# A hybrid decoder step on one core: row-wise final states, regrouped projection, interleaved mix, filled attention with threshold steps on GpSimd

## The chip, the cores and the metric
The kernel runs on one core of a Trainium2 chip. The core has TensorE (PE, the matrix engine; its weight loads are shown as PEld), VectorE (DVE), ScalarE (ACT), GpSimd (POOL) and SyncE (SP, which here issues most transfers), and 16 DMA engines. The metric is the device time of one execution in microseconds (us). A granted clock of 1.0 in the profile is TensorE at 2.4 GHz, 0.5 is 1.2 GHz.

## The reference
One layer of a decoder for a prompt of 4096 tokens and 8 samples of 4 tokens (width 1024), all in float32. Cut to what matters here:

```
h = rms_norm(x) * (1 + scale1) + shift1
q,k,v,iq,ik,iw,xr,yg = split(h @ w_in)        # 512,128,128,256,32,8,512,512 columns
scores = sum_h iw * relu(iq . ik)             # indexer, keys s <= t only
idx = top_k(scores, 256)                      # per query
attn = softmax(q . k[idx]) @ v[idx]
rnn, conv_new, h_last = rglru(conv(xr), yg)   # recurrence over time; final states are outputs
x += gate1 * (concat(rms_norm(attn), rms_norm(rnn)) @ w_out)
h = rms_norm(x) * (1 + scale2) + shift2
x += gate2 * moe(h)                           # top-1 of 4 groups, top-2 of 8 experts
```

Outputs are the two y arrays, k, v and indexer k of both groups, and the final states: the last three conv inputs (3 x 512 for the prompt, 24 x 512 for the samples) and the last hidden state (1 x 512 and 8 x 512).

## The kernel before
The program is a row of phases with a barrier of all engines between them: conditioning, projection (`phase_project`), attention of the prompt (`phase_attend`), attention of the samples, mix and router (`phase_mix`), dispatch, experts, combine. A token tile has 128 rows; there are 33 (the last holds the 32 sample tokens).

**Projection.** For each tile PE transposes the normed rows (pTh, L566), multiplies 1064 columns in token-major form (ptm, L583) in three groups of 512, 512 and 40 columns, and 1024 columns of the recurrent branch in channel-major form (pcm, L607). A float32 matmul is two instructions on PE. DVE does rotary, convolution and scan, ACT the copies out of PSUM and the gates. The final states lie with channels along the partitions. After the last tile SP writes them with 21 transfers whose destination is transposed, element by element (L299 to L305).

**Attention.** The tiles are worked in the order 0, 1, 2, 4, ..., 30, 31, 29, ..., 3. A planner in Python lays the work of all tiles out in 681 beats, which every engine runs through in the same order: `qk` (logits L886, one unit is 512 keys of a pair of heads), `dot` and `wsum` (indexer scores L897, L907), `raw`, `find` (the search for the 256th largest score), `mask`, `exp`, `turn` (transposes L917), `evac`, `pv` (values L928), `unload`, `norm`. Three tiles are in work at once. The search takes 33 passes of bisection per tile. In a pass DVE counts the scores over the threshold in the first part of the row (L989) and ACT in the rest (L798); then DVE joins the two counts and moves the threshold with three operations on one column (`decide`, L1029, L1031, L1032). The next pass of both engines waits for that (semaphore `thr`). The planner splits each row by the load of the two engines, and charges DVE 0.7 us a pass for overhead. `decide` stands on DVE before its reads of the logits (L1071) when its own part of the count is the longer, else after the first of them. GpSimd only builds the head weights (L785), once a tile. PE waits for DVE to have read the previous logits (`ttr`) before it writes new ones, and for ACT to have read the previous dots (`relu`) before the next dots.

**Mix.** A loop over tiles, unrolled by two (`body(st, par)`), in which each engine handles several tiles at different steps. On PE a step is: two halves of the output projection (aT and rT with w, four groups of eight 512-wide instructions, L1324, L1328), transposes of h2 of the tile before (L1335), transposes of attn of the next (L1343), router logits (L1350, 36 columns), sum of squares of rnn (L1357, 1 column), and the ranks of the experts' tokens (L1364, L1365). The logits wait for ACT's copy of the transposes just made.

## Time and profile before
| | us |
|---|---|
| three timed runs, lowest, median, highest | 8017.85, 8036.21, 8036.22 |
| profiled execution, its own time | 8007.34 |
| its span from first to last instruction | 8005.7 |
| mean granted clock of TensorE | 0.848 |
| PE busy over the span | 6342.1 (79%) |
| DVE busy | 4547.1 (57%) |
| ACT busy | 4238.9 (53%) |
| POOL busy | 871.2 (11%) |

Busy times of engines overlap and can't be added. A row of groups gives busy time and mean time of one instruction, then the idle time of its engine just before it and what ended that idle time. Matmuls are pipelined: each is shown longer than the distance to the next, so the starts of groups tell the pace.

### The profile page before, as it was taken

How to read it: one execution, taken by the hardware profiler on the slowest of the kernel's cores; microseconds unless marked ns; L12 is line 12 of the kernel's file. 1: busy time of each engine (PE TensorE's matmuls, PEld its weight loads, DVE VectorE, ACT ScalarE, POOL GpSimd, SP SyncE). 2: the span in 40 equal slices, each digit the busy share in tenths (PEclk: the TensorE clock that was granted, in tenths of full speed). 3: DMA queues.
4: the chain of work that ended last, by engine and by line, in shares of the span. 5: the costliest groups of instructions: out<-in, count | busy, mean ns of one | idle time of the engine just before them, and what ended most of it. 6: DMA issues, size and time to landing. Idle time of an engine off the chain costs nothing. (4 is left out here: it accounts for less than half of the span.)

```text
span 8005.7 us, 105501 instructions
## 1 busy us (share of the span) xinstructions
PE 6342.1 (79%) x35632; PEld 3835.5 (48%) x35632; DVE 4547.1 (57%) x12446; ACT 4238.9 (53%) x6107; POOL 871.2 (11%) x1464
## 2 busy tenths in 40 slices
PE   7999993678788888888888877747999569999940
PEld 2777772233333333344444444436555256677630
DVE  1555552877777877788878877853555401001025
ACT  1555551577877877888888877512333112122224
POOL 0111110000000000000000000000111233333334
PEclk9999996567787878889989888867888689999975
DMA  5121116000000000000000000024322178888877
GB/s 195 43 44 44 44 39 15 11 7 7 7 4 4 6 4 4 3 6 4 6 4 6 6 6 8 9 90 152 101 94 94 43 248 335 322 336 338 319 259 247
DMA packets 317008, 703.61 MB, mean 88 GB/s; under 512 B 139022, under 2 KB 185102, under 8 KB 275849
## 3 DMA queue, kind: packets, MB, share of 16 engines
q0 software_dynamic: 71520, 432.08, 14.6%
q1 hardware_dynamic: 243972, 257.29, 11.3%
q10 hardware_dynamic: 1094, 8.85, 0.3%
q8 instruction: 236, 3.87, 0.2%
q14 instruction: 186, 1.52, 0.1%
HBM read 559.43 MB, written 138.83 MB: 87 GB/s over the span
## 5 line engine op out<-in xcount | busy, mean ns | idle before, releaser
L798 ACT ACTIVATE at_junk<-at_key,at_thr 128x1024 int8<-128x1024 int16 (+56 forms) x858 | 1225.1, 1428 | 376.6 <-DVE at_thr L1032 335.7
L989 DVE TENSOR_SCALAR_CACHE_REDUCE at_junk<-at_key,at_thr 128x384 int8<-128x384 f32 (+51 forms) x990 | 1301.9, 1315 | 47.0 <-DVE at_runs L1054 1.5
L886 PE MATMUL at_pS<-keep_KT,at_q 64*128 64x512 f32 (+3 forms) x2304 | 736.5, 722 | 337.7 <-DVE at_mx L1071 337.1
L897 PE MATMUL at_pD<-keep_IKT,at_iq 32*128 32x512 f32 (+3 forms) x2272 | 742.8, 736 | 169.0 <-ACT at_relu L822 168.1
L917 PEld LDWEIGHTS at_pT<-keep_ident,at_sm 128*128 128x128 f32 x4224 | 545.4, 162 | 599.5 <-issue 586.6
L917 PE MATMUL at_pT<-keep_ident,at_sm 128*128 128x128 f32 x4224 | 701.4, 317 | 74.6 <-issue 54.7
L1071 DVE CUSTOM_DVE_ANT_0 at_sm<-at_pS,at_drop 128x512 f32<-128x512 f32 (+3 forms) x1152 | 697.7, 643 | 98.4 <-PE at_pS L886 96.1
L928 PE MATMUL at_pO<-at_pt_sb,keep_V 128*64 128x128 f32 x8448 | 660.3, 302 | 8.3 <-DVE at_oT L1084 4.5
L847 ACT ACTIVATE at_pt_sb<-at_pT 128x1024 f32<-128x1024 f32 (+3 forms) x576 | 546.4, 949 | 206.2 <-PE at_pT L917 205.3
L822 ACT ACTIVATE at_relu<-at_pD 128x1024 f32<-128x1024 f32 (+3 forms) x568 | 538.4, 948 | 160.6 <-PE at_pD L897 159.8
L2050 DVE TENSOR_TENSOR ex_gu<-ex_pg,ex_sg 128x256 f32<-128x256 f32 x98 | 41.6, 425 | 988.0 <-ACT ex_sg L2032 988.0
L928 PEld LDWEIGHTS at_pO<-at_pt_sb,keep_V 128*64 128x64 f32 x8448 | 508.6, 150 | 169.5 <-issue 160.8
L583 PE MATMUL pj_ptm<-keep_w_in,pj_hT 128*128 128x512 f32 (+1 forms) x1584 | 515.9, 488 | 0.0
L897 PEld LDWEIGHTS at_pD<-keep_IKT,at_iq 32*128 32x128 f32 x2272 | 201.6, 216 | 612.9 <-issue 326.8
L607 PE MATMUL pj_pcm<-pj_hT,keep_w_in 128*128 128x128 f32 x4224 | 477.1, 275 | 0.0
L607 PEld LDWEIGHTS pj_pcm<-pj_hT,keep_w_in 128*128 128x128 f32 x4224 | 474.3, 192 | 0.0
L837 ACT ACTIVATE at_sm<-at_sm,at_negm 128x512 f32<-128x512 f32 (+24 forms) x256 | 431.0, 1684 | 62.5 <-DVE at_negm L1078 62.5
L1997 PE MATMUL ex_pg<-ex_wg,ex_xT 128*128 128x256 f32 x1568 | 380.9, 398 | 88.5 <-DMA ex_wu<-in_exp_w_up,ex_wi 84.6
L886 PEld LDWEIGHTS at_pS<-keep_KT,at_q 64*128 64x128 f32 x2304 | 204.2, 217 | 466.1 <-DVE at_mx L1071 393.3
L785 POOL TENSOR_TENSOR at_bigw<-at_sel,at_wcol 128x256 f32<-128x256 f32 x30 | 18.5, 617 | 3700.6 <-PE at_pW L907 3571.0
L2032 ACT ACTIVATE ex_sg<-ex_pg 128x256 f32<-128x256 f32 x98 | 37.6, 384 | 703.6 <-PE ex_pu L1997 703.6
L583 PEld LDWEIGHTS pj_ptm<-keep_w_in,pj_hT 128*128 128x128 f32 x1584 | 262.6, 191 | 253.1 <-issue 253.1
(417 smaller groups left out, 9811.5 us busy)
## 6 DMA issues: line engine op xcount, KB each, us to landing
scratch_ys<-ex_y SPq DMA_DIRECT2D x98, 512.0 KB, 2.7
scratch_x<-mx_x SPq DMA_DIRECT2D x33, 512.0 KB, 6.4
scratch_h<-mx_h SPq DMA_DIRECT2D x33, 512.0 KB, 2.7
cb_x<-scratch_x SPq DMA_DIRECT2D x33, 512.0 KB, 4.5
pj_x<-in_x_prompt SPq DMA_DIRECT2D x32, 512.0 KB, 3.3
mx_x<-in_x_prompt SPq DMA_DIRECT2D x32, 512.0 KB
out_y_prompt<-cb_out SPq DMA_DIRECT2D x32, 512.0 KB, 3.3
scratch_qT<-pj_qT SPq DMA_DIRECT2D x33, 384.0 KB, 2.5
```

What stands on the lines that cost most here:

```text
L583: last = e.matmul(ptm[:, n, 0:hi - lo], hT[:, t % 2, k, :], w[:, k, lo:hi], start=k == 0, stop=k == DC - 1)
L607: last = e.matmul(pcm[:, c // RC, c % RC, :], w[:, k, C_XR + c * P:C_XR + (c + 1) * P], hT[:, t % 2, k, :], start=k == 0, stop=k == DC - 1)
L798: e.activation(junk[:, at], src[:, at], ACT.Sign, bias=bias, scale=-1.0, accum_out=cA[:, :]).then_inc(s["cnt"], 1)
L822: e.activation(r[:, n % 3, :, 0:w], pD[:, :, 0:w], ACT.Relu).then_inc(s["relu"], 1)
L837: last = e.activation(row, row, ACT.Exp, bias=negm[:, n % 2, kv:kv + 1], scale=-1.0, accum_out=den[:, n % 8, kv, 0:1])
L847: e.activation(PTs[:, m % 2, :, 0:w], pT[:, :, 0:w], ACT.Copy).then_inc(s["evac"], 1)
L886: last = e.matmul(pS[:, kv, 0:w], Q[rows, t % 2, p, :], KT[rows, c * CUT:c * CUT + w], start=True, stop=True)
L897: last = e.matmul(pD[:, k, 0:w], IQ[rows, t % 2, hh, :, :].rearrange("p g n -> p (g n)"), IKT[rows, c * CUT:c * CUT + w], start=True, stop ...
L917: last = e.transpose(pT[:, kv, j:j + P], sm[:, kv, at + j:at + j + P], ident)
L928: last = e.matmul(pO[HD * kv:HD * kv + HD, 0:P], V[:, k, HD * kv:HD * kv + HD], PTs[:, m % 2, kv, j:j + P], start=k == 0, stop=k == TILE[t])
L989: ch.then(e.tensor_scalar(junk[:, at], src[:, at], value, None, ALU.is_ge, ALU.add, accum_out=cD[:, :]))
L1071: e.tensor_tensor_reduce(sm[:, kv, at:at + w], pS[:, kv, 0:w], drop[:, t % 2, c * CUT:c * CUT + w], -HD ** -0.5, -NEG, ALU.add, ALU.min, m ...
```

## The change
Final states: DVE copies the states into one buffer, channels along the partitions and 36 state rows side by side, PE transposes it, ACT copies it out, and SP writes four transfers of whole rows. Projection: the three column groups become 355, 355 and 354. Attention: for tiles with at least four chunks of keys (`guided`, 20 tiles) GpSimd decides after each pass, DVE's count raises a semaphore `found`, the planner charges 0.2 for 0.7 us, and PE runs matmuls without a reader (`keep_busy`) before the dots of a beat, as many columns as bring its planned time to 70% of the beat. Mix: every engine's step is reordered; the wide groups are mixed with narrow instructions, the sum of squares moves to the tile's own step, and logits, router and ranks to one step later.

```diff
-                e.dma_start(S["rglru_prompt"][0:1, :].rearrange("o (c p) -> p (o c)", p=P), hlast[:, :]).then_inc(s["last"], 16)
-                for c in range(RC):
-                    at = slice(c * P, (c + 1) * P)
-                    e.dma_start(S["conv_prompt"][:, at].rearrange("j p -> p j"), xr[:, (PT - 1) % 2, c, P:P + 3]).then_inc(s["last"], 16)
...
+                e.wait_ge(s["endS"], 1)
+                at = 0
+                for name, n in (("rglru_prompt", 1), ("conv_prompt", 3), ("rglru_sample", NS), ("conv_sample", 3 * NS)):
+                    e.dma_start(S[name], endT[at:at + n, :]).then_inc(s["last"], 16)
+                    at += n
...
-                        for n, (lo, hi) in enumerate(((0, 512), (512, 1024), (1024, C_XR))):
+                        for n, (lo, hi) in enumerate(((0, TM), (TM, 2 * TM), (2 * TM, C_XR))):
...
+        guided = lambda t: CH(t) >= 4
...
-            v += 0.7 * len(passes)
+            v += sum(0.2 if guided(t) else 0.7 for t, i in passes)
...
+            counts = sum(L(t) for t, i in passes) * VECTOR * SCALAR / (VECTOR + SCALAR)
+            fills.append(int(max(0.0, FILL * max((v + a) / 2 + counts, 1.6 * len(passes)) - pe) / ARRAY))
...
+                def decide(t, i):
+                    n_act = L(t) - splits[t, i]
+                    e.wait_ge(s["cnt"], counted(t, i + 1 if i < 16 else i + 2))
+                    ch.ready()
...
+                    step = float(1 << (15 - i % 16))
+                    ch.link(e.tensor_scalar(kk[:, :], cA[:, :], 0.5, (2 * TOPK - 0.5 - n_act) / 2, ALU.mult, ALU.add))
+                    e.wait_ge(s["found"], found(t, i) + 1)
+                    ch.link(e.tensor_scalar(dlt[:, :], cD[:, :], kk[:, :], step, ALU.is_ge, ALU.mult))
+                    moved = e.tensor_scalar(thr[:, :], dlt[:, :], thr[:, :], -max(step / 2, 1.0), ALU.add, ALU.add)
...
+                def keep_busy(columns, dotted):
+                    if columns < 32:
+                        return
+                    wait(e, s["relu"], dotted)
+                    for at in range(0, columns, CUT):
+                        e.matmul(pD[:, 0, 0:min(CUT, columns - at)], ident, KT[:, 0:min(CUT, columns - at)], start=True, stop=True)
...
                     sums = list(beat.get("wsum", []))
+                    keep_busy(columns, dotted)
...
+                        e.wait_ge(s["aT"], t + 1)
+                        wait(e, s["ua"], 2 * t)
+                        e.wait_ge(s["sqr"], t + 1)
+                        wait(e, s["ssb"], t)
+                        for c in range(RC):
+                            last = e.matmul(pab[:, 0, :], aT[:, c, :], w[:, c, 0:CUT], start=c == 0, stop=c == RC - 1)
+                            if c == RC - 1:
+                                last.then_inc(s["aa"], 1)
+                            last = e.matmul(pss[:, :], sqr[:, c, :], one[:, :], start=c == 0, stop=c == RC - 1)
...
+                    for c in range(RC):
+                        logit(c)
+                        if here:
+                            last = e.matmul(pab[:, 1, :], rT[:, par, c, :], w[:, RC + c, 0:CUT], start=c == 0, stop=c == RC - 1)
```

The second half of the projection is interleaved with the other four logit matmuls and with the rank matmuls in the same way.

## Rows read from the trace of the kernel before
**Rows 1.** Busy time by stage: stretch, length, engines with counts, granted clock, DMA share, GB/s
```profile
128.00:1263.00 1135.00, 1103.59 (x6864) 849.56 (x6864) 597.35 (x1752) 584.89 (x1315) 132.59 (x200) 0.98 0.15 43
1263.00:1371.00 108.00, 0.00 (x0) 0.00 (x0) 0.00 (x0) 0.00 (x0) 0.00 (x0) 0.50 1.04 2
1371.00:5234.00 3863.00, 3101.08 (x19655) 1529.18 (x19655) 3053.79 (x8363) 2995.94 (x3740) 18.46 (x30) 0.82 0.02 6
...
5590.00:6325.00 735.00, 681.31 (x2344) 381.72 (x2342) 416.12 (x1538) 221.67 (x424) 94.64 (x291) 0.88 0.28 92
```
**Rows 2.** Instructions in order of time, end of projection: start, duration, engine, line, operation
```profile
1262.63 0.29 DVE L490 SCALAR_TENSOR_TENSOR pj_y<-pj_h,pj_g 128x128 f32<-128x128 f32 x1
...
1335.67 8.94 SPq L305 DMA_DIRECT2D out_conv_sample<-pj_xw  x3
1370.81 0.36 SPq L747 DMA_DIRECT2D at_causal<-in_causal_tab  x1
```
**Rows 3.** DMA issues: count, size, median us from issue to landing
```profile
out_conv_sample<-pj_xw SPq DMA_DIRECT2D x12, 4.0 KB, 24.7
```
**Rows 4.** Waits of the DMA queue, 1200 to 1420 us: total, times, longest
```profile
SPq L249 <- DMA out_conv_sample<-pj_xw: 18.2, 1, 18.2
```
**Rows 5.** Order of time, projection: weight loads of the 40-wide group
```profile
1226.09 1.75 PEld L583 LDWEIGHTS pj_ptm<-keep_w_in,pj_hT 128*128 128x128 f32 x15 [0.24 <-issue]
```
**Rows 6.** Order of time, mix, ACT: the same instruction thirteen tiles apart
```profile
5612.38 1.02 ACT L1295 ACTIVATE mx_hT<-mx_pTh 128x1024 f32<-128x1024 f32 x1 [3.62 <-PE mx_pTh L1335]
...
5900.77 1.02 ACT L1295 ACTIVATE mx_hT<-mx_pTh 128x1024 f32<-128x1024 f32 x1 [3.13 <-PE mx_pTh L1335]
```
**Rows 7.** Order of time, mix, PE: the projection's groups of one tile
```profile
5905.97 5.12 PE L1324 MATMUL mx_pab<-mx_w,mx_aT 128*128 128x512 f32 x8
5910.92 3.60 PE L1328 MATMUL mx_pab<-mx_w,mx_rnnT 128*128 128x512 f32 x8
5914.36 3.60 PE L1324 MATMUL mx_pab<-mx_w,mx_aT 128*128 128x512 f32 x8
```
**Rows 8.** Groups of instructions in attention: busy, mean ns, idle before and its releasers
```profile
L798 ACT ACTIVATE at_junk<-at_key,at_thr 128x1024 int8<-128x1024 int16 (+56 forms) x858 | 1225.1, 1428 | 376.6 <-DVE at_thr L1032 335.7 <-DVE at_key L1009 22.9 <-DVE at_thr L1040 13.2
L886 PE MATMUL at_pS<-keep_KT,at_q 64*128 64x512 f32 (+3 forms) x2304 | 736.5, 722 | 337.7 <-DVE at_mx L1071 337.1
L847 ACT ACTIVATE at_pt_sb<-at_pT 128x1024 f32<-128x1024 f32 (+3 forms) x576 | 546.4, 949 | 206.2 <-PE at_pT L917 205.3
L822 ACT ACTIVATE at_relu<-at_pD 128x1024 f32<-128x1024 f32 (+3 forms) x568 | 538.4, 948 | 160.6 <-PE at_pD L897 159.8
L1031 DVE TENSOR_SCALAR at_delta<-at_cnt_dve,at_kk 128x1 f32<-128x1 f32 x832 | 178.3, 214 | 29.5
L1032 DVE SCALAR_TENSOR_TENSOR at_thr<-at_delta,at_thr 128x1 f32<-128x1 f32 x960 | 155.4, 162 | 32.7
L1029 DVE TENSOR_SCALAR at_kk<-at_cnt_act 128x1 f32<-128x1 f32 x832 | 125.6, 151 | 190.1 <-ACT at_junk L798 186.8
L1054 DVE TENSOR_TENSOR_SCAN at_runs<-at_mark,at_runs 128x1024 bf16<-128x1024 bf16 (+7 forms) x48 | 90.3, 1882 | 0.6 <-issue 0.2
```
**Rows 9.** Order of time, mix, one DVE and three GpSimd operations
```profile
5902.54 1.23 DVE L1445 TENSOR_TENSOR mx_x<-mx_x,mx_u 128x1024 f32<-128x1024 f32 x1
5903.48 0.33 POOL L97 TENSOR_TENSOR mx_rs<-mx_ss,keep_norm_k 128x1 f32<-128x1 f32 x1 [19.03 <-ACT mx_sqa L1307]
...
5905.03 0.19 POOL L97 TENSOR_TENSOR mx_rs<-mx_ss,keep_norm_k 128x1 f32<-128x1 f32 x1 [0.31 <-DVE mx_ss L1450]
5905.30 0.19 POOL L98 TENSOR_TENSOR mx_rs<-mx_rs,keep_norm_k 128x1 f32<-128x1 f32 x1
```
**Rows 10.** Order of time, attention, PE: first unit of a beat and of the next
```profile
3824.09 1.13 PE L886 MATMUL at_pS<-keep_KT,at_q 64*128 64x512 f32 x4
...
3829.25 1.13 PE L886 MATMUL at_pS<-keep_KT,at_q 64*128 64x512 f32 x4
```
**Rows 11.** Busy time of the stretch of attention from 3500 to 4000
```profile
3500.00:4000.00 500.00, 428.85 (x3060) 222.82 (x3062) 417.63 (x957) 431.24 (x445) 1.85 (x3) 0.92 0.02 4
```

More of the change, by code:

```diff
@@ L1114, in _ @@
                         find(t, what, i)
-                        early = what == "pass" and VECTOR * splits[t, i] > SCALAR * (L(t) - splits[t, i])
+                        early = what == "pass" and not guided(t) and VECTOR * splits[t, i] > SCALAR * (L(t) - splits[t, i])
                         if early:
@@ L1120, in _ @@
                         del left[:2]
-                        if what == "pass" and not early:
+                        if what == "pass" and not guided(t) and not early:
                             decide(t, i)
@@ L1316, in body, with logit @@
                 def body(st, par):
+                    here, logits, ranks = valid(st), valid(st - 2), valid(st - 3)
+                    def logit(k):
+                        if logits:
+                            last = e.matmul(plg[:, :], hT[:, k, :], wr[:, k, :], start=k == 0, stop=k == DC - 1)
+                            if k == DC - 1:
+                                last.then_inc(s["lg"], 1)
                     t = st
-                    if valid(t):
+                    if here:
@@ L1344, in body @@
                         last.then_inc(s["Ta"], 1)
+                    t = st
+                    if here:
+                        wait(e, s["ua"], 2 * t + 1)
+                    for c in range(RC):
+                        logit(RC + c)
+                        if here:
+                            last = e.matmul(pab[:, 0, :], aT[:, c, :], w[:, c, CUT:D], start=c == 0, stop=c == RC - 1)
+                    if here:
+                        last.then_inc(s["aa"], 1)
                     t = st - 1
@@ L1346, in body @@
                     if valid(t):
[L1347 to L1348 removed]
+                        e.wait_ge(s["h2"], t + 1)
+                        wait(e, s["hT"], t)
                         for k in range(DC):
[L1350 to L1358 removed]
@@ L1359, in body @@
-                    t = st - 2
-                    if valid(t):
+                            last = e.transpose(pTh[:, k, :], h2[:, 1 - par, k * P:(k + 1) * P], ident)
+                        last.then_inc(s["Th"], 1)
+                    t = st
+                    if here:
+                        wait(e, s["u"], 2 * t + 1)
+                        for c in range(2):
+                            e.matmul(pab[:, 1, :], rT[:, par, c, :], w[:, RC + c, CUT:D], start=c == 0, stop=False)
+                    t = st - 3
@@ L1365, in body @@
+                    if ranks:
                         e.matmul(prk[:, 1, :], ones[:, :], both, start=True, stop=True).then_inc(s["rk"], 1)
+                    if here:
+                        e.matmul(pab[:, 1, :], rT[:, par, 3, :], w[:, RC + 3, CUT:D], start=False, stop=True).then_inc(s["ab"], 1)
                 steps(e, body)
@@ L1424, in body @@
                         e.tensor_tensor(E[:, q, 2, :, :], E[:, q, 0, :, :], E[:, q, 1, :, :], ALU.add).then_inc(s["choice"], 1)
+                    t = st
+                    if valid(t):
+                        e.wait_ge(s["rsb"], t + 1)
+                        joined(0)
+                    t = st - 1
+                    if valid(t):
+                        q = 1 - par
+                        tab = sa if isinstance(t, int) and t == PT else pr
+                        if not isinstance(t, int) or t >= 2:
+                            pair(e, "st", t - 2, q, 2)
+                        wait(e, s["Th"], t - 1)
+                        e.wait_ge(s["xn"], t + 1)
+                        e.tensor_tensor(h2[:, q, :], xn[:, :], tab[:, 1, :], ALU.mult).then_inc(s["hmul"], 1)
+                        e.wait_ge(s["hmul"], t + 1)
+                        e.tensor_tensor(h2[:, q, :], h2[:, q, :], tab[:, 2, :], ALU.add).then_inc(s["h2"], 1)
+                    t = st - 3
+                    if valid(t):
+                        q = 1 - par
                         e.wait_ge(s["ex"], t + 1)
```

224 lines of the change are left out of this document (129 added, 95 removed).

## The prediction
> **What bounds the kernel now.** I read the page's head and its slices first, then one table of busy time by stage. The span of the profiled execution is 8005.7 us and its own time 8007.3 us; the three timed runs have a median of 8036.2 us, 0.36% more. All differences below are taken from the profiled execution and then put on the median. The stage table [rows 1] shows what the reader must keep apart. The projection (128 to 1263 us) has TensorE (PE) busy 97% at a granted clock of 0.98: it is PE-bound. Then come 108 us in which no compute engine does anything. Attention takes 3863 us with VectorE (DVE) at 79%, ScalarE (ACT) at 78% and PE at 80%, but PE at a granted clock of 0.82: a coupled pipeline with no engine full. The mix (5590 to 6325) has PE at 93% at 0.88. The sample part, experts and combine are not touched by the change. I don't use the chain that ended last: it covers only the last stage.
>
> **Final states as rows.** DVE writes the last y at 1262.63 + 0.29 = 1262.9 us; SP then issues 21 transfers to the state outputs, the last three of them over 8.9 us to 1344.6, waits 18.2 us for their landing [rows 4], which makes 1362.8, and attention's first transfer is issued at 1370.8 [rows 2]. The median time to landing of the conv_sample pieces is 24.7 us [rows 3]; the 108 us move 2 GB/s with the DMA engines reported full [rows 1], so it is the number of elements, not bytes. The 8 us from 1362.8 to 1370.8 are the barrier into attention and stay. The change puts in this tail four small DVE copies, each 0.2 to 0.3 us (the 128x128 operation at 1262.63 took 0.29 [rows 2]), four 128-wide transposes (0.5 us), one copy of 4x128 columns on ACT (0.6 us), and four transfers of whole 2 KB rows, 36 runs in all for 21 times 128 and more; I give them 3 us, with 25 us, the landing of a conv_sample piece today [rows 3], as the far end. Six us in place of 100: **-94 us**, between -72 and -97. PE is at 1.2 GHz there, which may double half a microsecond.
>
> **Projection in thirds.** Column groups of 512, 512 and 40 become 355, 355 and 354. A 512-wide instruction (two per matmul) takes 3.43/8 = 0.43 us at full clock [rows 7]; of the 16 instructions of the 40-wide group 15 take 1.75 us, so 0.117 each, set by their weight loads [rows 5]. One tile now: 32 x 0.43 + 16 x 0.117 = 15.6 us. After: columns cost 0.43/512 us, so 48 x 0.298 = 14.3 us. 1.3 us for each of 33 tiles = **-42 us**, since PE is 97% busy over the stage [rows 1]. Bounds: -36 (something else shows) to -46. ACT copies the same 1064 columns in another cut and is 52% busy in the stage (585 of 1135 us [rows 1]), so it hides this.
>
> **Mix.** The period is (5900.77 - 5612.38)/13 = 22.2 us [rows 6]. In one tile, four groups of eight 512-wide matmul instructions start 3.43 us apart, but the first takes 4.95 us (5905.97 to 5910.92) after PE had stood for hT and the rank step [rows 7]. The reordered body has at full clock 4 x 3.43 = 13.7, and 40 narrow instructions (12 transposes, 16 for the logits, 8 for the sum of squares, 4 for the ranks) at 0.117 [rows 5], 4.7: 18.4 us. I take 19.0 with half a microsecond of waits. Do the inputs arrive? h2 of the tile before is the late one: from the end of the previous PE step, joined, gate, residual and two table operations on DVE (four of them 1.23, as L1445 [rows 9], and 0.75), square and scale on ACT (1.25 + 1.15) and three GpSimd steps (1.1): 9.2 us, plus about 3.5 queued behind the rank, router and joined work on DVE. PE asks for it after 13.6 us. The loads now wait for the same x1 and have about 5 us until PE's transposes of the next tile: the thinnest cover of this stage. The router moves one tile later, so one more short step at the end (2 us, counted in the 19.0). (22.2 - 19.0) x 33 = **-105 us**. If the first group stays cold (+1.5 us a tile) it is -56.
> By the Trainium skill ("TensorE: Matmul & The Clock Gate", What happens when you issue a matmul) the queue pulls weight loads ahead of running matmuls. The narrow instructions of [rows 5] don't come closer than 0.117 us; taken as hiding all 24 narrow loads between wide matmuls it would be an estimate of 16 us a tile and about -190 us. One load ahead is what I assume, so each pair of narrow instructions still pays.
>
> **Attention, threshold step on GpSimd.** Guided tiles are those with at least four chunks: 20 tiles x 33 passes = 660. Each loses three DVE operations of 0.151, 0.214 and 0.162 us [rows 8]: 0.527 x 660 = 348 us of DVE. The planner knows (0.2 for 0.7 per pass) and moves counts: its own arithmetic gives DVE 1,223,776 columns for 1,049,536, so 174,240 x 1.042 ns = +182 us there and 174,240 x 0.834 ns = -145 us on ACT. DVE: 3054 - 348 + 182 = 2888 us; ACT 2851. GpSimd's own step: an operation of 128x1 is 0.19 us and a linked pair starts 0.27 apart [rows 9]; three linked ones some 0.85 us against 0.6 on DVE. In exchange the decision no longer waits in DVE's queue: DVE waited 187 us for ACT's counts and ACT 336 us for thresholds [rows 8], partly because the decision stood behind reads of PE's logits. In 345 of 501 beats (rounds of the planner's schedule) of these tiles there is one pass, and the other work of the beat covers 0.85 us. The head weights (0.62 us every 100 us) now share GpSimd's queue with the decisions; they are placed a beat early.
>
> **Attention, busy fill.** Before the dots of a beat PE now multiplies up to 70% of the planned beat: 262,850 columns in 344 beats; two instructions of 0.43 us for 512 columns [rows 7] make 1.67 ns a column, 438 us at full clock. Real work at full clock, by one beat that has all five kinds of work and runs from 3824.09 to 3829.25 [rows 10]: 5.16 us for 512 columns, of which the weighted sum (1.0) comes with every second unit only; 528 units of 4.66 make 2460 us. Together 2900 us. It fits under 3500 us (83%). What it buys: at granted clock 0.92 (3500 to 4000) DVE is 83.5% and ACT 86% busy [rows 11], against 79% and 78% at 0.82 over the stage [rows 1]. ACT waits 205 + 160 us for PE's results [rows 8].
> Sum: 2888 us of DVE work at a share of 82.5% is 3500 us, **-363 us**. Bounds: at 77% 3750 (-113), at 86% 3358 (-505). I take a value near the high-clock slice, one point lower as the fill stands in PE's way.
>
> **Forecast.** 94 + 42 + 105 + 363 = 604 us. 8007 - 604 = 7403 for a profiled execution, 8036 - 604 = **7432** on the median.
>
> **Rivals.**
> *A. Fill on the path (slower).* PE is in order; the fill stands before the dots and what follows. PE's idle time is now before logits (337 us [rows 8]) and before dots, that is before the fill's place, so fill may come on top rather than into it. Place: beats with fill; price 438 us at full clock, with the gain in DVE share lost. -94 - 42 - 105 + 438 = +197: 8233. It turns to slower once more than 241 us of fill is unhidden and nothing comes back. For: ACT reads dots last in its beat, PE is 80% busy. Against: the fill is sized below the beat, and full clock returns 3101 - 2460 = 641 us of PE time. 7%.
> *B. The decision gets late.* 0.3 us more for each of 660 passes on both engines' way (200 us) and GpSimd held up. The trace shows it: L97, 0.19 us when free, took 0.33 and ended at 5903.81, 0.04 after DVE's two-input operation had ended at 5903.77 [rows 9]. In attention DVE has such operations, the scans alone 1.9 us each [rows 8]; a decision met by one waits a microsecond, for some 100 passes 100 us, mostly on ACT. Attention then gains about 100: 341 in all, 7695. Against: while DVE scans, its own next count is behind it anyway. 15%.
> By the Trainium skill ("SBUF — State Buffer", Who interferes with whom) a DVE instruction with two SBUF inputs and a GpSimd instruction that reads SBUF shut each other out for the whole instruction. The row agrees.
> *C. The fill only pays for itself.* Clock up, waits as now: half of DVE's 348 us, 165 us net: 406 in all, 7630. For: part of the low share comes from passes chained in dense beats, not from PE. 18%.
> *D. Everything fits.* Attention -505, mix -150: 791, 7245. 12%.
>
> **Chances.** Forecast 48%, B 15, C 18, D 12, A 7. Range 7220 to 7700: it takes in B, C and D. Faster by over 0.3% (24 us, about what can be told from no change) 92%, same 1%, slower 7%.
>
> **What would show it.** The gap after the projection under 20 us; its tile period 32.0; attention's granted clock above 0.93 and DVE share 80 to 85%; ACT's waits for thresholds now named for GpSimd and shorter than 336 us in total; mix period 18.5 to 19.5 at 0.97 or more. Wrong: waits of ACT for dots (now 160 us) doubled means A; a clock still below 0.88 in attention means that the fill does not do its work.

## The result, and the profile after

The changed kernel takes 7813.8 us (median of four runs, 7805.2 to 7837.3) against 8027.0 us for the kernel before on the same chip: a ratio of 0.974, 95% interval 0.9713 to 0.9768. I had forecast 7432, with a range of 7220 to 7700. The sign was right, but 214 us were gained of 604 (8036 - 7432), and the time is outside the range; 214 is what the medians give, the two profiled executions differ by 191. The profiled execution has a span of 7814.2 us and a granted clock of 0.904 (before 0.848).

The busy time by stage answers to [rows 1]. The first row is the projection, the second the gap behind it, the third attention from its first transfer to the sample's first, the fourth most of the mix (cut as in [rows 1]), the fifth the stretch of [rows 11]. In each row the engines stand in the order PE, PEld, DVE, ACT, POOL.

```profile
128.00:1226.00 1098.00, 1066.74 (x6864) 890.82 (x6864) 596.84 (x1753) 584.42 (x1315) 132.41 (x200) 0.98 0.16 44
1226.00:1239.00 13.00, 1.04 (x4) 0.45 (x4) 0.43 (x4) 0.59 (x1) 0.00 (x0) 0.50 0.06 11
1239.00:5094.00 3855.00, 3353.81 (x21040) 1663.85 (x21040) 2906.95 (x6324) 2858.29 (x3740) 673.81 (x2070) 0.91 0.02 6
5430.00:6141.00 711.00, 626.27 (x2376) 355.13 (x2376) 416.82 (x1551) 221.72 (x429) 91.20 (x297) 0.96 0.30 97
3500.00:4000.00 500.00, 455.12 (x3155) 237.27 (x3155) 391.59 (x672) 408.17 (x449) 93.91 (x299) 0.94 0.02 5
```

From the two traces, each stage measured between the same two instructions (the mix here from its first transfer to the first of the dispatch behind it):

| Stage | before, us | after, us | difference | forecast |
|---|---|---|---|---|
| projection, to the end of its last y | 1262.9 | 1225.9 | -37 | -42 |
| gap to attention's first transfer | 107.9 | 13.0 | -95 | -94 |
| attention, to the sample's first transfer | 3871.3 | 3855.5 | **-16** | **-363** |
| sample, to the mix's first transfer | 304.8 | 309.8 | +5 | 0 |
| mix | 787.1 | 737.2 | -50 | -105 |

Attention is where the gain is missing, and the third row shows in what form. The work went as the sum said: DVE 3054 to 2907 us (forecast 2888), ACT 2996 to 2858 (2851), the clock 0.82 to 0.91 (forecast above 0.93). The time did not follow: DVE is now busy 75% instead of 79%, while I had divided by 82.5%. The stretch from 3500 to 4000, whose 83.5% I had leaned on, is at 78% at a still higher clock.

The groups of instructions in attention (busy us, mean ns, idle before them and who ended it) answer to [rows 8]:

```profile
L1061 DVE TENSOR_SCALAR_CACHE_REDUCE at_junk<-at_key,at_thr 128x384 int8<-128x384 f32 (+52 forms) x990 | 1483.2, 1498 | 212.4 <-POOL at_thr L829 180.7 <-DVE at_key L1054 0.9 <-POOL at_thr L839 0.5
L860 ACT ACTIVATE at_junk<-at_key,at_thr 128x448 int8<-128x448 f32 (+48 forms) x858 | 1079.4, 1258 | 462.6 <-POOL at_thr L829 330.5 <-DVE at_thr L1111 88.6 <-DVE at_key L1088 25.2
L948 PE MATMUL at_pS<-keep_KT,at_q 64*128 64x512 f32 (+3 forms) x2304 | 659.4, 651 | 217.5 <-DVE at_mx L1152 216.3
L909 ACT ACTIVATE at_pt_sb<-at_pT 128x1024 f32<-128x1024 f32 (+3 forms) x575 | 544.8, 947 | 219.2 <-PE at_pT L979 218.3
L1004 PE MATMUL at_pD<-keep_KT,keep_ident 128*128 128x512 f32 (+26 forms) x1380 | 572.7, 540 | 77.5 <-ACT at_relu L884 77.0
L884 ACT ACTIVATE at_relu<-at_pD 128x1024 f32<-128x1024 f32 (+3 forms) x568 | 538.6, 948 | 225.3 <-PE at_pD L959 224.5
L828 POOL TENSOR_SCALAR at_delta<-at_cnt_dve,at_kk 128x1 f32<-128x1 f32 x640 | 248.8, 389 | 513.7 <-DVE at_junk L1061 488.5 <-POOL at_kk L826 1.8
L829 POOL TENSOR_SCALAR at_thr<-at_delta,at_thr 128x1 f32<-128x1 f32 x640 | 205.7, 321 | 60.0
L826 POOL TENSOR_SCALAR at_kk<-at_cnt_act 128x1 f32<-128x1 f32 x640 | 171.7, 268 | 1779.6 <-ACT at_junk L860 1748.9 <-DVE at_junk L1061 30.8
```

DVE's counts in the kernel before, for comparison:

```profile
L989 DVE TENSOR_SCALAR_CACHE_REDUCE at_junk<-at_key,at_thr 128x384 int8<-128x384 f32 (+51 forms) x990 | 1301.9, 1315 | 47.0 <-DVE at_runs L1054 1.5
```

The reader is to see that waits moved. ACT's waits for the threshold were 336 us and are 331 + 89. DVE had almost nothing to wait for at its count, since it made the threshold itself; now it waits 181 us there for GpSimd. That is about as long as the 187 us that DVE had waited before for ACT's counts, at the head of the decision ([rows 8], L1029): taking the decision away did not take the wait away. PE's wait before the logits fell from 337 to 216 us, but ACT's wait for the dots, which stand behind the fill in PE's order, rose from 160 to 225, and its wait for the transposes from 205 to 218. The first two are the fill's doing: without it (e1 below) they are 323 and 161.

One decision in order of time, for a pass in which ACT's count is the last: the end of that count, then three linked GpSimd operations and DVE's next count.

```profile
2014.38 0.19 ACT L860 ACTIVATION_READ_ACCUMULATOR at_junk<-at_key,at_thr 128x1 f32 x1
2014.65 0.19 POOL L826 TENSOR_SCALAR at_kk<-at_cnt_act 128x1 f32<-128x1 f32 x1 [6.15 <-ACT at_junk L860]
2014.94 0.30 POOL L828 TENSOR_SCALAR at_delta<-at_cnt_dve,at_kk 128x1 f32<-128x1 f32 x1
2015.33 0.30 POOL L829 TENSOR_SCALAR at_thr<-at_delta,at_thr 128x1 f32<-128x1 f32 x1
2015.66 2.41 DVE L1061 TENSOR_SCALAR_CACHE_REDUCE at_junk<-at_key,at_thr 128x2112 int8<-128x2112 f32 x1 [4.16 <-POOL at_thr L829]
```

ACT's count ends at 2014.57, DVE's next one starts 1.09 us later. The three operations themselves take 0.98 of these, where I had assumed 0.85. DVE stands still for 4.16 us, and only 1.09 of them are the decision.

Taken over all 640 decisions of GpSimd in the trace, the time from the end of the later of the two counts to the end of the write of the threshold is 687 us. With VectorE deciding, the same 640 passes have 579 us in the kernel before. So the new threshold comes 108 us later in sum, although it no longer stands in DVE's queue.

The gap behind the projection is as worked out (it answers to [rows 2]); four transfers stand where 21 stood:

```profile
1225.58 0.29 DVE L492 SCALAR_TENSOR_TENSOR pj_y<-pj_h,pj_g 128x128 f32<-128x128 f32 x1
1226.22 0.21 DVE L561 COPY pj_x<-pj_xw 128x96 f32<-128x96 f32 x1
1229.09 0.30 SPq L304 DMA_DIRECT2D out_conv_sample<-pj_xn  x1
1238.87 0.37 SPq L772 DMA_DIRECT2D at_causal<-in_causal_tab  x1
```

### The profile page after: what moved, and what is told of

It reads as the page before. It is cut to its first block and busy times, and to the rows that moved or that the text cites. A ratio compares the mean times of both kernels' runs of the same rounds, so it can differ in the third digit from the quotient of the medians.

```text
span 7814.2 us, 109614 instructions
## 1 busy us (share of the span) xinstructions
PE 6497.6 (83%) x37020; PEld 3983.7 (51%) x37020; DVE 4398.3 (56%) x10410; ACT 4098.3 (52%) x6108; POOL 1516.3 (19%) x3504
## 5 line engine op out<-in xcount | busy, mean ns | idle before, releaser
L1061 DVE TENSOR_SCALAR_CACHE_REDUCE at_junk<-at_key,at_thr 128x384 int8<-128x384 f32 (+52 forms) x990 | 1483.2, 1498 | 212.4 <-POOL at_thr L829 180.7
L860 ACT ACTIVATE at_junk<-at_key,at_thr 128x448 int8<-128x448 f32 (+48 forms) x858 | 1079.4, 1258 | 462.6 <-POOL at_thr L829 330.5
L948 PE MATMUL at_pS<-keep_KT,at_q 64*128 64x512 f32 (+3 forms) x2304 | 659.4, 651 | 217.5 <-DVE at_mx L1152 216.3
L959 PE MATMUL at_pD<-keep_IKT,at_iq 32*128 32x512 f32 (+3 forms) x2272 | 675.4, 673 | 39.9 <-ACT at_relu L884 39.2
L979 PE MATMUL at_pT<-keep_ident,at_sm 128*128 128x128 f32 x4224 | 646.1, 299 | 17.9 <-issue 9.5
L1004 PE MATMUL at_pD<-keep_KT,keep_ident 128*128 128x512 f32 (+26 forms) x1384 | 573.6, 539 | 77.5 <-ACT at_relu L884 77.0
L990 PE MATMUL at_pO<-at_pt_sb,keep_V 128*64 128x128 f32 x8448 | 614.7, 288 | 0.7 <-DVE at_oT L1165 0.7
L826 POOL TENSOR_SCALAR at_kk<-at_cnt_act 128x1 f32<-128x1 f32 x640 | 171.7, 268 | 1779.6 <-ACT at_junk L860 1748.9
L1004 PEld LDWEIGHTS at_pD<-keep_KT,keep_ident 128*128 128x128 f32 x1384 | 249.0, 200 | 475.5 <-issue 319.2
L591 PE MATMUL pj_ptm<-keep_w_in,pj_hT 128*128 128x355 f32 (+1 forms) x1584 | 479.7, 462 | 0.0
```

Source lines behind the costliest of these rows:

```text
L591: last = e.matmul(ptm[:, n, 0:hi - lo], hT[:, t % 2, k, :], w[:, k, lo:hi], start=k == 0, stop=k == DC - 1)
L860: e.activation(junk[:, at], src[:, at], ACT.Sign, bias=bias, scale=-1.0, accum_out=cA[:, :]).then_inc(s["cnt"], 1)
L948: last = e.matmul(pS[:, kv, 0:w], Q[rows, t % 2, p, :], KT[rows, c * CUT:c * CUT + w], start=True, stop=True)
L959: last = e.matmul(pD[:, k, 0:w], IQ[rows, t % 2, hh, :, :].rearrange("p g n -> p (g n)"), IKT[rows, c * CUT:c * CUT + w], start=True, stop ...
L979: last = e.transpose(pT[:, kv, j:j + P], sm[:, kv, at + j:at + j + P], ident)
L990: last = e.matmul(pO[HD * kv:HD * kv + HD, 0:P], V[:, k, HD * kv:HD * kv + HD], PTs[:, m % 2, kv, j:j + P], start=k == 0, stop=k == TILE[t])
```

## Experiments: the two parts of attention, one by one

All are edits of the changed kernel. Because the part from the mix on differs by up to 37 us between single profiled executions (e1's is the longest, most of it in experts and combine, which no edit touches), I give the attention stage of the profile beside the median. The medians come from several sets of runs. The kernel before, run beside each set, has 8027.0 us beside the changed kernel, 8021.5 beside e1 to e4, 8028.0 beside e5 to e8 and 8024.1 beside e9 to e12, so differences of a few microseconds between medians of different sets say nothing.

**e1: no fill.**

```diff
-        FILL = 0.7
+        FILL = 0.0
```


> The changed kernel (7813.8 us) without the extra products between the passes of attention; GpSimd still decides the passes, and head, tail, projection and mix stay as changed. Theory 1 (the fill stands on the path and eats what its clock gives): the attention stretch, 3855 us with the fill, becomes shorter without it, 3700 to 3780, in spite of a granted clock back near 0.85; the span falls to 7650 to 7740. Theory 2 (the fill is paid from idle time and its clock is worth 100 us or more; what the step lost is the late decision on GpSimd): the stretch grows to 3950 or more and the span to 7910 or more. Theory 3 (the fill only pays for itself): within 30 us of 7814.

**e2: VectorE decides all passes, fill kept.**

```diff
-        guided = lambda t: CH(t) >= 4
+        guided = lambda t: False
```

The edit does three things: DVE decides, the planner charges 0.7 again and so goes back to the old split of the counts, and because it sizes the fill by the same load, the fill grows (1602 instructions and 658 us over the whole stage, in place of 1384 and 574).

> The changed kernel with the decision of each pass on VectorE for all tiles (as before the change), the fill kept. Theory 1 (fill on the path, the move of the decision good): VectorE gets some 150 us of work back, span 7900 to 7960. Theory 2 (the decision on GpSimd comes late: 1.09 us behind ScalarE's count against about 0.6, on about 340 passes at the end of a chain that nothing covers): span 7650 to 7740, in spite of VectorE's added work. Theory 3 (one cancels the other): within 30 us of 7814.

**e3: both edits.**

```diff
-        FILL = 0.7
+        FILL = 0.0
...
-        guided = lambda t: CH(t) >= 4
+        guided = lambda t: False
```


> Neither fill nor GpSimd's decision in attention; head, tail, projection and mix as changed. By the sums of the three parts as the two traces show them (tail 95, projection 37, mix 50) the span is 8007 - 182 = 7825, whatever theory holds, if attention then is as it was before the change (3871 us from its first transfer to the sample's first). If attention's own loop was changed in another way that costs or saves, the span differs from 7825 by that; and with the other two runs it says whether the two parts of attention add up or stand in each other's way.

| Kernel | median of 4, us | profiled span | attention stage | clock |
|---|---|---|---|---|
| before | 8021.5 (7 runs) | 8005.7 | 3871.3 | 0.848 |
| changed | 7813.8 | 7814.2 | 3855.5 | 0.904 |
| e1, no fill | 7819.9 | 7829.8 | 3837.4 | 0.860 |
| e2, DVE decides | 7838.1 | 7842.7 | 3865.2 | 0.906 |
| e3, neither | 7844.9 | 7843.6 | 3882.9 | 0.856 |

Neither part was a loss and neither was much of a gain. The three parts outside attention make nearly all of it: 8021.5 - 7844.9 = 177 us, where the stages give 182. (e3's span is 7844 where 7825 was expected; 12 of these us are in attention.) The decision on GpSimd, with the split of the counts that goes with it, brings 25 us on the median without the fill (e3 to e1; no run of the one reaches into those of the other) and 24 with it (e2 to the changed kernel), but there the runs overlap (7811 to 7844 and 7805 to 7837) and the attention stage differs by 10. The fill brings 6 to 7, less than four runs can tell from nothing; within attention it gains 18 us where DVE decides and costs 18 where GpSimd does. Of 0.05 more granted clock nothing arrived that the median could show.

The start times of attention's stores show where. These are the fourth, tenth, twentieth and thirtieth of its 32 stores (start, duration, queue, line), in the changed kernel:

```profile
1529.51 0.36 SPq L790 DMA_DIRECT2D scratch_attn<-at_out  x1
2241.63 0.36 SPq L790 DMA_DIRECT2D scratch_attn<-at_out  x1
4037.53 0.36 SPq L790 DMA_DIRECT2D scratch_attn<-at_out  x1
5057.92 29.42 SPq L790 DMA_DIRECT2D scratch_attn<-at_out  x3
```

The same four in e1 (no fill):

```profile
1503.45 0.36 SPq L790 DMA_DIRECT2D scratch_attn<-at_out  x1
2216.52 0.36 SPq L790 DMA_DIRECT2D scratch_attn<-at_out  x1
4015.39 0.36 SPq L790 DMA_DIRECT2D scratch_attn<-at_out  x1
5036.71 29.42 SPq L790 DMA_DIRECT2D scratch_attn<-at_out  x3
```

In e2 (VectorE decides):

```profile
1526.80 0.36 SPq L790 DMA_DIRECT2D scratch_attn<-at_out  x1
2231.33 0.36 SPq L790 DMA_DIRECT2D scratch_attn<-at_out  x1
4012.74 0.36 SPq L790 DMA_DIRECT2D scratch_attn<-at_out  x1
5065.31 20.48 SPq L790 DMA_DIRECT2D scratch_attn<-at_out  x2
```

In e3 (neither):

```profile
1507.74 0.36 SPq L790 DMA_DIRECT2D scratch_attn<-at_out  x1
2215.34 0.36 SPq L790 DMA_DIRECT2D scratch_attn<-at_out  x1
4041.14 0.36 SPq L790 DMA_DIRECT2D scratch_attn<-at_out  x1
5085.91 0.34 SPq L790 DMA_DIRECT2D scratch_attn<-at_out  x1
```

From each stage's first transfer (1238.9, 1235.7, 1237.0 and 1239.9) the lengths are:

| | start to 4th | to 10th | to 20th | to 30th |
|---|---|---|---|---|
| changed | 291 | 712 | 1796 | 1020 |
| e1, no fill | 268 | 713 | 1799 | 1021 |
| e2, DVE decides | 290 | 705 | 1781 | 1053 |
| e3, neither | 268 | 708 | 1826 | 1045 |

Read down the columns. The fill costs 22 to 23 us before the fourth store, whoever decides. There the clock does rise, but the work slows down. The first 60 us in the changed kernel, by engine as above:

```profile
1240.00:1300.00 60.00, 50.62 (x183) 20.23 (x184) 29.34 (x136) 16.31 (x37) 1.80 (x3) 0.73 0.08 17
```

The same stretch in e1 (whose stage starts 3 us earlier):

```profile
1240.00:1300.00 60.00, 45.38 (x174) 16.24 (x176) 39.60 (x185) 20.77 (x48) 2.42 (x4) 0.50 0.10 21
```

Clock 0.73 against 0.50, and yet DVE gets through 29 us of work instead of 40 (39 if e1's stretch is taken 3 us earlier): rival A, on a small scale. In the third column GpSimd's decision alone gains 27 us over e3 and the fill alone 45, but both together 30. In the fourth column only GpSimd's decision gains (24 to 32 us), and the fill alone costs 8. So the fill does gain, in the large tiles and where DVE decides, and loses it again elsewhere.

The stretch of [rows 11] in e2, in order as above:

```profile
3500.00:4000.00 500.00, 454.92 (x3197) 239.93 (x3196) 413.82 (x974) 428.18 (x452) 1.85 (x3) 0.96 0.02 5
```

DVE has its old work here and is 83% busy at a clock of 0.96, the same share as the kernel before had at 0.92. More clock did not raise it.

## Experiments: what does attention answer to?

If the stage doesn't follow DVE's work divided by a share, what does it follow? I added a known amount in four places, one at a time. e5 and e6 change the time between the last count and the new threshold and give no other engine more or less work.

**e5: one more linked operation in the decision.**

```diff
                     ch.link(e.tensor_scalar(dlt[:, :], cD[:, :], kk[:, :], step, ALU.is_ge, ALU.mult))
+                    ch.link(e.tensor_scalar(dlt[:, :], dlt[:, :], 1.0, None, ALU.mult))
```


> The changed kernel with one more linked GpSimd operation of 128x1 in each decision (the step multiplied by one): nothing more on VectorE or ScalarE, 0.3 us more (a linked operation here is 0.27 to 0.4) between the last count and the new threshold, 640 times, 190 us in all. Theory L (attention is bound by the ring threshold, count, decision, threshold, and not by any engine's work): the span grows by 130 to 190 us, to 7945 to 8005. Theory E (it is bound by the work of VectorE and ScalarE, and the decision lies beside other work): under 60 us, 7814 to 7875. Theory S (the coupling of the engines' orders, each wait only moves to another place): in between, 60 to 120.

**e6: a decision of one operation.** It leaves out the comparison of the two counts with 256: the threshold always steps down, so attention keeps another set of keys. Both counts are still taken and waited for.

```diff
-                    ch.link(e.tensor_scalar(kk[:, :], cA[:, :], 0.5, (2 * TOPK - 0.5 - n_act) / 2, ALU.mult, ALU.add))
                     e.wait_ge(s["found"], found(t, i) + 1)
-                    ch.link(e.tensor_scalar(dlt[:, :], cD[:, :], kk[:, :], step, ALU.is_ge, ALU.mult))
-                    moved = e.tensor_scalar(thr[:, :], dlt[:, :], thr[:, :], -max(step / 2, 1.0), ALU.add, ALU.add)
+                    moved = e.tensor_scalar(thr[:, :], thr[:, :], -max(step / 2, 1.0), None, ALU.add)
```


> The changed kernel with the decision of the larger tiles cut to a single operation: the threshold always steps down, the two counts are taken and waited for but not used (this leaves out the search's comparison, so what attention keeps is another set; the number and shape of all other instructions stay). The path from ScalarE's count to the threshold goes from 1.09 to about 0.45 us, on 640 passes: 410 us less in the ring. Theory L: 280 to 400 us less, 7410 to 7530. Theory E: 0 to 60 less. Theory S: 100 to 200 less, 7610 to 7710.

**e7: more work on VectorE.**

```diff
...
                         done.then_inc(s["found"], 1)
+                        ch.ready()
+                        ch.then(e.memset(more[:, :], 0.0))
```


> The changed kernel with a memset of 128x256 on VectorE behind each of its counts in the larger tiles, 660 of some 0.15 to 0.3 us: 100 to 200 us of work more for VectorE, nothing in the ring of the threshold itself. Theory E (VectorE's work counts in full, since it is one of the two engines that share the counts): the span grows by the work added, 100 to 200. Theory L: under 40. Theory S: about half of it.

**e8: more work on ScalarE.**

```diff
...
+                    if guided(t):
+                        spent.append(1)
+                        wait(e, s["more"], len(spent) - 1)
+                        e.activation(more[:, :], causal[:, :], ACT.Copy).then_inc(s["more"], 1)
...
```


> The same on ScalarE: a copy of 128x128 behind each count in the larger tiles, 660 of about 0.2 to 0.25 us, 130 to 165 us of work. Theory E: the span grows by 100 or more. Theory L: under 40. Theory S: half. If ScalarE's slope is larger than VectorE's, ScalarE's order (its piece comes behind evacuation, raw scores and TensorE's products) is the later one in a beat, and the planner's move of counts to VectorE did not go far enough; if smaller, too far.

What was added, by its group (busy us, mean ns, idle before it). In e5:

```profile
L829 POOL TENSOR_SCALAR at_delta<-at_delta 128x1 f32<-128x1 f32 x640 | 146.6, 229 | 52.9
```

In e7:

```profile
L1065 DVE MEMSET at_more<- 128x256 f32 x660 | 179.5, 272 | 1.7
```

In e8:

```profile
L867 ACT ACTIVATE at_more<-at_causal 128x128 f32<-128x128 f32 x660 | 197.0, 298 | 0.0
```

| Kernel | what was changed | median | attention stage | time per us changed |
|---|---|---|---|---|
| e5 | decision +200 us (146.6 + 52.9, 640 times 0.31) | +86 | +85 | 0.43 |
| e6 | decision -376 us | -140 | -141 | 0.37 |
| e7 | DVE +180 us | +34 | +13 | 0.07 to 0.19 |
| e8 | ACT +197 us | +32 | +43 | 0.16 to 0.22 |

The 376 us of e6 are read from its trace in the same way as the 687 above: from the later count to the threshold it has 310 us over the 640 passes. Read so, e5 has 880, which is 194 us more and a slope of 0.44.

So none of my three theories holds alone. Attention does not answer to DVE's work (theory E: 1.0): 81 to 93% of each microsecond given to DVE vanishes in a wait. It answers most to the ring threshold, count, decision, threshold, and even there by less than half (0.37 to 0.44, up and down). By the stores the price of a longer decision depends on the tile. In e5 the fifth, tenth, fifteenth, twentieth and 25th stores start here:

```profile
1614.17 0.36 SPq L790 DMA_DIRECT2D scratch_attn<-at_out  x1
2269.77 0.36 SPq L790 DMA_DIRECT2D scratch_attn<-at_out  x1
3189.43 0.36 SPq L790 DMA_DIRECT2D scratch_attn<-at_out  x1
4091.95 0.36 SPq L790 DMA_DIRECT2D scratch_attn<-at_out  x1
4771.23 0.36 SPq L790 DMA_DIRECT2D scratch_attn<-at_out  x1
```

In the changed kernel they start at 1614.5, 2241.6, 3140.1, 4037.5 and 4686.5. Each interval holds 150 to 163 lengthened decisions, 47 to 51 us in all, and it grew by 28, 21, 5 and 30 us. The searches of the third interval are those of the largest tiles, mostly 23 to 31, with one pass in nearly every beat; the smaller tiles have more passes than beats, so that many a beat holds two one behind the other. That suggests that other work of the beat covers a longer decision in the largest tiles. But e6's decision, shortened by 376 us, takes 39, 37, 35 and 27 us off the same four intervals, and the largest tiles gain as much as the others. So their decision is not covered either; why they don't mind 0.31 us more is open, and no run changed the passes per beat alone.

**e9: GpSimd decides, the old split of the counts.**

```diff
-            v += sum(0.2 if guided(t) else 0.7 for t, i in passes)
+            v += sum(0.7 for t, i in passes)
```


> The changed kernel, GpSimd deciding, but with the planner's old charge of 0.7 us per decision on VectorE, so that the counts are split between VectorE and ScalarE as before the change: VectorE about 180 us less work, ScalarE about 145 us more. From the slopes measured so far (VectorE 34 us of time for 180 us of work, ScalarE 32 for 197): -34 + 24 = -10, so 7795 to 7825. If the ring of the threshold counts (both counts end at the same time only if the split follows the load of the beat), the worse balance costs more than that: 7840 or above. If ScalarE's count is the late one today, moving more to it costs 50 or more.

7820.6 us (7797.9 to 7832.9), attention 3849.0: no difference that four runs can tell. The groups show the planner's move undone (DVE's counts 1483.2 to 1301.8 us, ACT's 1079.4 to 1225.0), so it was worth nothing that shows, as two like slopes imply. The edit is not clean: with the larger charge the fill grows here too, to e2's 1602 instructions. For the same reason e9 and e2 differ in nothing but the engine that decides, and that alone is 3849.0 against 3865.2, 16 us of the stage in GpSimd's favour.

## Experiments: the mix

The mix's period is not 19.0 us. From the first to the last of ACT's 33 copies of the transposed h2 ([rows 6]) it is 20.2 us a tile on the mean, where the kernel before has 21.9. In order of time, TensorE in two tiles of the changed kernel, 20.06 us apart: it stands before its first logit product.

```profile
5805.64 0.41 PE L1411 MATMUL mx_plg<-mx_wr,mx_hT 128*128 128x36 f32 x2 [1.51 <-DVE mx_k L1522]
...
5825.70 0.38 PE L1411 MATMUL mx_plg<-mx_wr,mx_hT 128*128 128x36 f32 x2 [1.57 <-DVE mx_k L1522]
```

**e4: the logits are read first.**

```diff
...
+                    t = st - 3
+                    if valid(t):
+                        e.wait_ge(s["lg"], t + 1)
+                        e.tensor_tensor(lg[:, :], plg[:, :], rbias[:, :], ALU.add).then_inc(s["lgr"], 1)
...
-                        wait(e, s["gmax"], st - 2)
+                        wait(e, s["lgr"], st - 2)
```


> The changed kernel, with one edit in the mix: VectorE reads the logits of a tile first in its step (sum of product and bias), and the next tile's logit product waits for that read alone and not for the maximum behind it; the rank block of the tile four steps back comes after. Theory 1 (the 0.75 to 1.5 us that TensorE waits per tile for VectorE's maximum is why the period is 20.0 and not 19.0 us): period 19.0 to 19.3, span 7785 to 7795. Theory 2 (that wait only takes the place of a later one, as for the tile's load, or of the pair rhythm of 1.08 us itself): period 19.8 to 20.0, span 7805 to 7815.

7811.9 us against 7813.8, no change. The wait is gone, and another has its place, 20.2 us apart in e4's trace:

```profile
5807.52 0.66 PE L1442 MATMUL mx_pT<-keep_ident,mx_attn 128*128 128x128 f32 x4 [1.78 <-DMA mx_x<-in_x_prompt]
...
5827.71 0.66 PE L1442 MATMUL mx_pT<-keep_ident,mx_attn 128*128 128x128 f32 x4 [1.80 <-DMA mx_x<-in_x_prompt]
```

This is the cover that the prediction called the thinnest. SP issues the three loads 0.2 us behind VectorE's x1 of two tiles back, which ends 3.5 us behind TensorE's last product of the step (5817.1 and 5820.6 in e4's trace), though only the residual's buffer has to wait for it.

**e10: e4, and the residual's load on a semaphore of its own.**

```diff
-                        wait(e, s["x1"], t - 1)
...
                         e.dma_start(at_[:, q, :], rows(S["attn"], t)).then_inc(s[f"ld{q}"], 16)
...
+                        wait(e, s["x1"], t - 1)
-                        e.dma_start(x[:, q, :], src).then_inc(s[f"ld{q}"], 16)
+                        e.dma_start(x[:, q, :], src).then_inc(s[f"xl{q}"], 16)
...
+                        pair(e, "xl", t, par, 1)
```


> The earlier reading of the logits in the mix, and beside it the residual's load on a semaphore of its own: the loads of attention's rows and the recurrent part no longer wait for the x1 of two tiles back, only the residual's does. Theory (the mix's period of 20 us is a ring: x1, load, transposes, products, x1; taking VectorE's maximum out of TensorE's way only showed it as a wait of 1.8 us for the load): that wait goes and the period is TensorE's own 18.2 to 18.6 us; 1.6 us for 31 tiles is 50 us, span 7755 to 7775. Rival: the next input (h2 of the tile before, or the residual, 3 us later than today at the ring's start) takes the wait over, period 19.5 to 20, span 7800 or more.

The same transposes in e10's trace:

```profile
5712.63 0.60 PE L1442 MATMUL mx_pT<-keep_ident,mx_attn 128*128 128x128 f32 x4
...
5730.91 0.60 PE L1442 MATMUL mx_pT<-keep_ident,mx_attn 128*128 128x128 f32 x4
```

The period is 18.28 us without a wait (18.2 on the mean), close to the 18.4 that I had summed for a tile without waits. The mix takes 665.9 us in place of 737.2. The median is 7737.8 us (7733.7 to 7755.8), 76 less than the changed kernel and better than the 7755 to 7775 expected; the profile from the mix's first transfer to the end gives 59 less (2410 to 2351). The mix was a ring through the loads, and e4 is the one place where a wait that was taken away came back whole as another.

## Experiments: a version that beats both

The table of stores says where each part of attention pays. **e11** leaves the fill out of the first beats and lets GpSimd decide only from the fifth tile of the descending half on (`t` is the place in the order of tiles):

```diff
-        guided = lambda t: CH(t) >= 4
+        guided = lambda t: CH(t) >= 4 and t > 20
...
+            if k == 7:
+                warm = base
...
-            fills.append(int(max(0.0, FILL * max(
+            fills.append(0 if len(fills) < warm else int(max(0.0, FILL * max(
```


> Attention only: GpSimd decides for the last six large tiles of the order alone (from the fifth tile of the descending half on), VectorE for the others, and no fill in the beats of the first small tiles. From the spacing of the stores: GpSimd's decision lost 23 to 25 us over the ascending half against VectorE's and gained about 30 in the descending one, and the fill cost 19 us before the fourth store and gained afterwards. Both cut: 3855 - 25 - 19 = 3811 for attention, span 7770. If the store spacings were noise, or the fill's early cost is paid later in a colder clock: 3850 and 7810.

7776.7 us (7773.4 to 7783.5), attention 3814.0 where 3811 was expected. Its four lengths are 268, 707, 1778 and 1025 us: each is within 5 us of the best of its column in the table of stores. The two edits were not run one by one.

**e12** is the edits of e10 (with e4's) and of e11 together, in one kernel:

```diff
...
+        guided = lambda t: CH(t) >= 4 and t > 20
...
+                        e.dma_start(x[:, q, :], src).then_inc(s[f"xl{q}"], 16)
```


> Both together (they touch different stages): 7814 - 44 - 50 = 7720, between 7700 and 7760. Attention 3811, mix period 18.2 to 18.6.

7706.6 us (five runs, 7701.9 to 7709.0), ratio to the kernel before 0.9599 (0.9583 to 0.9616): 107 us under the changed kernel, and faster than e10 and e11. Its attention takes 3803.6 us.

## Why the prediction was wrong, step by step

- **Final states as rows** (-94): right, -95. **Thirds** (-42): within its bounds, -37; the loads of two following tiles are 32.1 us apart, where they were 33.3.
- **Mix** (-105): half, -50. TensorE's own work of 18.4 us was right (e10: 18.2 on the mean, 18.28 in the rows). "I take 19.0 with half a microsecond of waits" was mis-sized: the waits were 2.0 us on the mean (20.2 less 18.2), and behind the one that the trace showed lay a second that it hid (e4), the one I had named and not priced. The 22.2 of the kernel before, taken from the middle of the loop, was a little high as well: over the whole loop it is 21.9, which makes 10 us of the miss.
- **Attention** (-363, measured -16): here are 347 of the 413 us by which the profiled execution misses its forecast, and the failed step is "Sum: 2888 us of DVE work at a share of 82.5% is 3500 us". The first factor was right (2907). The division was not: the share came out at 75.4%. It takes a busy share as a property of the clock and lets the time follow the work of an engine that was never full. Added work on DVE costs 0.07 to 0.19 of itself (e7), on ACT 0.16 to 0.22 (e8). Even my low bound, 77%, was this same division. With these slopes the 147 us less on DVE and 138 less on ACT are worth an estimated 32 to 58 us, and the threshold that comes 108 us later costs an estimated 40 to 47: between 15 us lost and 18 gained, where the stage gained 16. The same sum doesn't reach the 45 us that the move brings in the stage without the fill (e3 to e1; 25 on the median), so the slopes are a guide to the size and not the whole account.
- **The high-clock slice as evidence** (83.5% at clock 0.92): I read as the clock's effect what the clock did not make. In the same stretch e2 has 83% at 0.96 and the changed kernel 78% at 0.94, and e3 against e2 shows that the fill with its clock is worth 18 us net. The slice has the largest tiles, with one pass a beat; that these make its high share is my reading, and no run isolates it.
- **What is late next**, "the other work of the beat covers 0.85 us": it does not. A decision whose last count is ACT's takes 1.09 us up to DVE's next count, and the time follows the ring by 0.37 to 0.44 of each microsecond (e6, e5), in the largest tiles too when the decision gets shorter.
- **Rivals.** B's mechanism was there: the threshold comes 108 us later in sum (B said 200), worth an estimated 40 to 47 us of time. It was not the main loss: the move as a whole still gains. GpSimd's operations took 626 us, against 506 if all had their median of 0.19, 0.30 and 0.30 us. The missing 120 us are in 114 operations of more than 1.3 times their median, up to 2.4 us long, and the trace shows what stretches them, as B described. One of them, with the scan on DVE beside it; DVE's next count starts 0.53 us behind the scan:

```profile
2731.78 2.39 POOL L828 TENSOR_SCALAR at_delta<-at_cnt_dve,at_kk 128x1 f32<-128x1 f32 x1 [3.85 <-DVE at_junk L1061]
2731.73 2.34 DVE L1134 TENSOR_TENSOR_SCAN at_runs<-at_mark,at_runs 128x1024 bf16<-128x1024 bf16 x1
```

Of the 1920 operations 117 start inside one of four DVE operations that read two operands of many columns from SBUF (the scan, the two that follow it in the mask, and the turning of the keys' sign), and none of the 117 ends more than 0.02 us before it. 1412 start inside a count or a read of the logits, which read one such operand from SBUF (the logits lie in PSUM), and one of these is stretched. The Trainium skill ("SBUF — State Buffer", Who interferes with whom) states that a VectorE instruction with two SBUF inputs and a GpSimd instruction that reads SBUF exclude each other; this trace agrees. What the stretching costs in time was not measured by itself. A's mechanism was there too: the fill takes 22 us in the first tiles and lengthens ACT's wait for the dots from 161 (e1) to 225 us, while it shortens PE's. C named the fill rightly (it pays for itself), but gave DVE's relief 165 us where it has 25. The sum of the true parts, 95 + 37 + 50 + 16 and nothing else, was in none of the cases; every one of them let attention pay at least 100 us unless it got slower. The estimate of about -190 us for the mix, by which all narrow loads would be hidden, is not borne out either (last section).
- **Signs.** Gap under 20 us: seen. Clock above 0.93 in attention: 0.91. DVE share 80 to 85%: 75. ACT's waits for thresholds under 336: 331 for GpSimd's and 89 for VectorE's, so not shorter. Projection's tile period 32.0: 32.1. Mix period 18.5 to 19.5 at 0.97 or more: 20.2 at 0.96. ACT's wait for the dots doubled, as the sign of A: 160 to 225.

What stays open: e3's attention takes 12 us more than the kernel's before, with the same division of work, and the difference lies behind the fourth store (4, 3 and 4 us in the last three stretches of the table); what GpSimd's decision gains beyond the slopes; and why the two parts gain no more together than alone in the large tiles. I read the last as both drawing on the same idle time, but nothing here isolates that.

## What to carry to other kernels

When several engines are each 75 to 80% busy and wait for one another, don't take the time as work over share. Find its slope first: add a known dummy to each engine and to the latency between them, in one run each, and price a change by these slopes (they foresaw that e9 would change nothing that shows; work over share was 347 us off). Before pricing the removal of a wait, name what else that engine waits for in the same period and by how much it would be late; in the mix the hidden one was worth all of it.

## What the hardware showed that I had not expected

- A 128x1 GpSimd operation with per-partition operands has a median of 0.30 us, where one with immediates has 0.19; linked, three of them take 1.09 us from the end of ScalarE's count to the start of VectorE's next.
- Such an operation that starts beside a VectorE operation with two SBUF inputs lasts until that one is over, up to 2.4 us (117 of 117); beside a count or a read of the logits it does not (1 of 1412).
- A granted clock of 0.904 against 0.860 over the kernel, bought with 573 us of added products, changed the time by 6 us.
- Between two products of 512 columns a pair of narrow ones costs its full price: the mix's pairs of wide and narrow start 1.08 us apart, 0.86 for the wide and 0.22 for the narrow, and four narrow transposes in a row take 0.44, so the interleaving hid none of it. The Trainium skill ("TensorE: Matmul & The Clock Gate", What happens when you issue a matmul) states that the queue pulls weight loads ahead of running matmuls; read as hiding all narrow loads, it is not borne out by these 0.22 us.
